# Key tiles projected ahead of query tiles in a neighbourhood-attention stage, one key tile placed between first scores and first turns, and two early activation-table loads

### What does this kernel compute?

```python
def neighbourhood_attention(hl, hc, w_qkv, rpb, w_o, want_ctx):
    qkv = hl @ w_qkv                      # latent q, k, v on a 16 x 64 grid
    kv_c = hc @ w_qkv[:, D:]              # context k, v; context has no queries here
    def row_block(r):                     # 8 rows x 16 columns of neighbours
        s_win = (jnp.einsum('bhqd,bhrqcd->bhqrc', q_r, k_win).astype(jnp.float32) * scale
                 + bias[None].astype(jnp.float32))
        s_ctx = jnp.einsum('bhqd,bkhd->bhqk', q_r, k_ctx).astype(jnp.float32) * scale
        p = jax.nn.softmax(jnp.concatenate([s_win, s_ctx], axis=-1), axis=-1)
        return einsum(p_win, v_win) + einsum(p_ctx, v_ctx)
    o = lax.map(row_block, jnp.arange(rows))
    return o.transpose(...).reshape(B, S, D) @ w_o
```

### What was edited?

Tile order is now keys first (K 512, K 512, K 256, Q 512, Q 512). The projection's panels are split in the matching order. Pair 0's key loads are issued once its key tiles are stored, its query loads after its query tiles. The third tile of pair 1 (K 256) is multiplied whole, in bank 6, between the first four scores and the first turns; its fill of pair 0 is dropped, and the next tile takes 8 groups of 3 matmuls there. In the other pairs the chunks of the last three tiles move, and their drains go from groups 6, 11, 15, 21, 27 to 4, 10, 16, 22, 27. An activation of one column is put before the first Exp and one with Sqrt after projection step 6.

```diff
@@ -113,6 +113,7 @@
         eps_col = keep("eps_col", [P, 1])
         credit = keep("credit", [P, 4])
         silu_kept = keep("silu_kept", [P, KB])
+        warm = keep("warm", [P, 1])
         roots = keep("roots", [P, 2, BANK // P])
         spare = top[0]
 
@@ -410,8 +411,8 @@
                 return flat[:, start:start + 3 * P], 3 * P
             return tensor[:, slots[0]:slots[1] + 1:slots[1] - slots[0], :], 4 * P
 
-        QK_TILES = [(0, *tile) for tile in LAT] + [(1, *tile) for tile in ALL]
-        NQK, K_FIRST = len(QK_TILES), len(LAT)
+        QK_TILES = [(1, *tile) for tile in ALL] + [(0, *tile) for tile in LAT]
+        NQK, K_TILES = len(QK_TILES), len(ALL)
         QK_BANK, PV_BANK = 7, 6
 
         def value_bank(i, u):
@@ -420,15 +421,26 @@
 
         QK_MATMULS = 3 * KB
         FIRST_BANKS = (2, 3, 4, 5, 2, 4, 5)
+        AHEAD_BANK = 6
 
 
         def chunks(ahead, tile, group, counts):
             assert sum(counts) == QK_MATMULS
             return {group + n: (ahead, tile, sum(counts[:n]), sum(counts[:n + 1])) for n in range(len(counts))}
 
-        QK_CHUNKS = {**chunks(1, 2, 0, (5, 5, 5, 5, 4)), **chunks(1, 3, 6, (6, 6, 6, 6)), **chunks(1, 4, 11, (8, 8, 8)),
-                     **chunks(2, 0, 15, (5, 5, 5, 5, 4)), **chunks(2, 1, 21, (5, 5, 5, 5, 4))}
-        QK_DRAINED = {6: (1, 2), 11: (1, 3), 15: (1, 4), 21: (2, 0), 27: (2, 1)}
+        LATER_CHUNKS = {**chunks(1, 4, 10, (5, 5, 5, 5, 4)), **chunks(2, 0, 16, (5, 5, 5, 5, 4)),
+                        **chunks(2, 1, 22, (6, 6, 6, 6))}
+        QK_CHUNKS = {**chunks(1, 2, 0, (8, 8, 8)), **chunks(1, 3, 4, (5, 5, 5, 5, 4)), **LATER_CHUNKS}
+        FIRST_CHUNKS = {**chunks(1, 3, 0, (3,) * 8), **LATER_CHUNKS}
+        QK_DRAINED = {4: (1, 2), 10: (1, 3), 16: (1, 4), 22: (2, 0), 27: (2, 1)}
+
+        def chunk_of(i, group, reach):
+            table = FIRST_CHUNKS if isinstance(i, int) and i == 0 else QK_CHUNKS
+            return table.get(group, (reach + 1, 0, 0, 0))
+
+        def drained_at(i, group, reach):
+            first = isinstance(i, int) and i == 0 and group == 4
+            return (reach + 1, 0) if first else QK_DRAINED.get(group, (reach + 1, 0))
 
         V_BANKS = (4, 0, 1, 6, 7)
         V_FIRST = [(0, t) for t in range(8)] + [(1, t) for t in range(6)] + [(0, t) for t in range(8, TOK_TILES)]
@@ -687,16 +699,22 @@
                 sp.dma_start(bias_full[0:GRID_W, b, 1:REL], bias_dram[2 * i + b, :, 1:REL]).then_inc(bias_rows_in[b], 16)
                 sp.dma_start(bias_full[GRID_W:P, b, 1:REL], bias_dram[2 * i + b, :, 0:REL - 1]).then_inc(bias_rows_in[b], 16)
 
-            def load_heads(i, b):
-                sp.wait_ge(qk_out, 32 * NQK * (i + 1))
-                at_least(sp, s_ready, 16 * i + 8 * b - 8)
+            def load_queries(i, b):
                 for part in range(2):
                     sp.dma_start(q_st[part * DH:(part + 1) * DH, b].bitcast(F32),
                                  q_dram[part][i, b * DH:(b + 1) * DH, :]).then_inc(qk_in[b], 16)
+
+            def load_keys(i, b):
                 for part, dst in enumerate((k_hi, k_lo)):
                     for half in range(2):
                         sp.dma_start(dst[half * DH:(half + 1) * DH, b].bitcast(F32),
                                      k_dram[part][i, b * DH:(b + 1) * DH, :]).then_inc(qk_in[b], 16)
+
+            def load_heads(i, b):
+                sp.wait_ge(qk_out, 32 * NQK * (i + 1))
+                at_least(sp, s_ready, 16 * i + 8 * b - 8)
+                load_queries(i, b)
+                load_keys(i, b)
 
             def load_v(i, b):
                 at_least(sp, pv_ready, 8 * i + 4 * b - 4)
@@ -716,13 +734,13 @@
                 for dst, dram in zip((o_hi, o_lo), o_dram):
                     sp.dma_start(dst[:, pair].bitcast(F32), dram[pair]).then_inc(o_most_in, 16)
 
+            load_qk_panel(1, 1)
             load_qk_panel(1, 0)
-            load_qk_panel(1, 1)
             sp.wait_ge(bias_in, 32 * HEADS)
             sp.wait_ge(v_ready, 4 * TOK_TILES)
             load_bias(0, 0)
             load_bias(0, 1)
-            for n in range(NQK):
+            for n in range(K_TILES):
                 store_qk(0, n)
             for n in range(V_STAGES):
                 sp.wait_ge(v_out[n], 32 * len(V_ORDER) // V_STAGES)
@@ -730,12 +748,18 @@
             sp.wait_ge(hi_done[3], base["qk"][3])
             sp.wait_ge(lo_done[2], base["qk"][2])
             sp.wait_ge(lo_done[3], base["qk"][3])
-            load_heads(0, 0)
+            sp.wait_ge(qk_out, 32 * K_TILES)
+            load_keys(0, 0)
+            store_qk(0, K_TILES)
             sp.wait_ge(rest_summed, MORE_GROUPS + V_LAST)
             load_v(0, 0)
+            store_qk(0, K_TILES + 1)
+            sp.wait_ge(qk_out, 32 * NQK)
+            load_queries(0, 0)
             store_qk(1, 0)
-            load_heads(0, 1)
+            load_keys(0, 1)
             store_qk(1, 1)
+            load_queries(0, 1)
 
             def attention(i, panels=True, heads=True, queries=True):
 
@@ -1369,7 +1393,7 @@
 
             def fill(i, group, reach):
 
-                ahead, tile, lo, hi = QK_CHUNKS.get(group, (reach + 1, 0, 0, 0))
+                ahead, tile, lo, hi = chunk_of(i, group, reach)
                 if ahead > reach:
                     return
                 if lo == 0:
@@ -1399,11 +1423,13 @@
             for u in range(2):
                 for ab in range(2):
                     scores(0, u, ab)
+            qk_matmuls(1, 2, AHEAD_BANK, 0, QK_MATMULS)
             pe.wait_ge(qk_lo_done, len(FIRST_BANKS))
             pe.wait_ge(v_lo_done, 4 * TOK_TILES + 4)
             pe.wait_ge(attn_consts, 5)
             turn(0, 0, 0)
             turn(0, 0, 1)
+            pe.wait_ge(qk_lo_done, len(FIRST_BANKS) + 1)
             attention(0, 2)
             with pe.Fori(1, PAIRS - 2) as i:
                 attention(i, 2)
@@ -1790,10 +1816,10 @@
 
             for n, bank in enumerate(FIRST_BANKS):
                 qk_high(n // NQK, n % NQK, bank)
-                if n == K_FIRST - 1:
+                if n == K_TILES - 1:
+                    split_hi("qk", 1, 1)
+                if n == NQK - 1:
                     split_hi("qk", 0, 1)
-                if n == NQK - 1:
-                    split_hi("qk", 1, 1)
 
 
             def exponentials(i, u, ab):
@@ -1831,7 +1857,7 @@
                 last = reach == 0
 
                 def drain(group):
-                    ahead, tile = QK_DRAINED.get(group, (reach + 1, 0))
+                    ahead, tile = drained_at(i, group, reach)
                     if ahead <= reach:
                         qk_high(i + ahead, tile)
 
@@ -1857,11 +1883,13 @@
                         drain(group0[u] + 3)
                     if u in (2, 5) and not last:
                         phase, n = ("qk", i + 2) if reach == 2 else ("wo", 0)
-                        split_hi(phase, (u - 2) // 3, n)
+                        split_hi(phase, (5 - u) // 3, n)
+            act.activation(warm[:], eps_col[:], ACT.Exp)
             act.wait_ge(attn_consts, 5)
             act.wait_ge(qk_in[0], 96)
             exponentials(0, 0, 0)
             exponentials(0, 0, 1)
+            qk_high(1, 2, AHEAD_BANK)
             attention(0, 2)
             with act.Fori(1, PAIRS - 2) as i:
                 attention(i, 2)
@@ -1882,6 +1910,8 @@
                     at_least(act, norms[3].summed, p // SLOTS)
                     act.activation(wo_squares[:, q % (2 * SLOTS), 0:tn], residual[:, p, t0:t0 + tn],
                                    ACT.Square).then_inc(norms[3].squared, 1)
+                if p == PAIRS - 2:
+                    act.activation(warm[:], eps_col[:], ACT.Sqrt)
             for b in range(len(LAT)):
                 norm_copy(3, LAT, b)
             for b in range(len(LAT)):
@@ -2465,6 +2495,7 @@
             bias_scores(0, 1, 0)
             invert(0, 0, 1)
             bias_scores(0, 1, 1)
+            qk_low(1, 2, AHEAD_BANK)
             attention(0, 2)
             with dve.Fori(1, PAIRS - 2) as i:
                 attention(i, 2)
@@ -2705,10 +2736,10 @@
                         out_low(*before(i, u), 16 * i + 2 * u + (4 if more else 2))
                     if u in (2, 5) and not last:
                         phase, n = ("qk", i + 2) if reach == 2 else ("wo", 0)
-                        split_lo(phase, (u - 2) // 3, n)
+                        split_lo(phase, (5 - u) // 3, n)
+            split_lo("qk", 1, 1)
+            tables(0, 0)
             split_lo("qk", 0, 1)
-            tables(0, 0)
-            split_lo("qk", 1, 1)
             normalise(0, 0, 0)
             normalise(0, 0, 1)
             attention(0, 2)
```

### What did one profiled run look like?

The page is one execution under the profiler, slowest core; times in us unless marked ns, Lnnn a source line. Parts: engine busy times, 40 slices in busy tenths (PEclk is TensorE's granted clock), DMA queues, the critical chain, the costliest instruction groups (busy, mean ns, idle before and its releaser), DMA issues.

```text
span 2986.6 us, 44684 instructions
## 1 busy us (share of the span) xinstructions
PE 2846.4 (95%) x15358; PEld 2391.1 (80%) x15358; DVE 2003.1 (67%) x3125; ACT 995.1 (33%) x1719; POOL 1121.6 (38%) x785
## 2 busy tenths in 40 slices
PE   4999999999999999999998999999798999999997
PEld 2888888678788888799998888888776878888885
DVE  3776675788777777755741666666646877777777
ACT  3211111412222222255521666666613232222222
POOL 1112111124755656300011444454421475555552
PEclk8999999999999999999999999999999999999998
DMA  8122214141111111286575555556650111111111
GB/s 300 47 67 69 85 60 95 38 133 43 43 56 50 49 56 49 95 281 225 170 178 154 152 166 154 143 148 163 200 194 32 43 44 55 49 49 56 49 56 64
DMA packets 194537, 310.61 MB, mean 104 GB/s; under 512 B 71808, under 2 KB 130176, under 8 KB 194432
## 3 DMA queue, kind: packets, MB, share of 16 engines
q1 hardware_dynamic: 194432, 309.22, 33.4%
HBM read 259.87 MB, written 53.22 MB: 105 GB/s over the span
## 4 chain that ended last, share of the span: by engine, by line
PE 83%; DVE 5%; DMA 3%; issue 3%; ACT 3%; POOL 2%; SPq 1%; DVEq 0%; POOLq 0%; ACTq 0%
PE psum L1127 20%; PE psum L982 19%; PE psum L943 17%; PE psum L1308 5%; PE psum L1172 4%; PE psum L1259 4%; PE psum L970 2%; PE psum L1183 2%; PE psum L1364 2%; PE psum L1333 2%; PE psum L1347 2%; DMA o_dram<-o_st_lo 2%; PE psum L874 1%; DVE residual L2016 1%; ACT pt_hi L1813 1%
## 5 line engine op out<-in xcount | busy, mean ns | idle before, releaser
L2016 DVE SCALAR_TENSOR_TENSOR residual<-psum,modulation,residual 128x512 f32<-128x512 f32 x896 | 641.6, 730 | 393.0 <-PE psum L982 389.7
L2536 POOL TENSOR_TENSOR w_lo<-raw,w_hi 128x1024 fp32r<-128x1024 f32 x124 | 309.1, 2500 | 1070.5 <-ACT w_hi L1461 1066.0
L982 PE MATMUL psum<-prod_hi,w_hi 128*128 128x512 f32 x896 | 353.6, 395 | 21.9 <-DVE residual L2016 7.9
L1461 ACT ACTIVATE w_hi<-raw 128x1024 fp32r<-128x1024 f32 x192 | 200.2, 1057 | 445.1 <-PE psum L943 215.1
L982 PE MATMUL psum<-prod_lo,w_hi 128*128 128x512 f32 x896 | 346.5, 387 | 0.0
L982 PE MATMUL psum<-prod_hi,w_lo 128*128 128x512 f32 x896 | 345.7, 386 | 0.0
L2569 POOL TENSOR_TENSOR w_lo<-raw,w_hi 128x512 fp32r<-128x512 f32 x170 | 251.7, 1480 | 200.7 <-ACT w_hi L1613 200.7
L1127 PE MATMUL psum<-act_hi,w_hi 128*128 128x512 f32 x680 | 266.1, 391 | 6.2 <-POOL w_lo L2569 6.0
L1127 PE MATMUL psum<-act_lo,w_hi 128*128 128x512 f32 x680 | 265.1, 390 | 0.0
L1127 PE MATMUL psum<-act_hi,w_lo 128*128 128x512 f32 x680 | 264.9, 390 | 0.0
L2418 DVE TENSOR_TENSOR pt_lo<-psum,pt_hi 128x512 fp32r<-128x512 f32 (+1 forms) x224 | 145.8, 652 | 138.0 <-ACT pt_hi L1813 137.7
(11 more groups left out here) (242 smaller groups left out, 6667.1 us busy)
## 6 DMA issues: line engine op xcount, KB each, us to landing
raw<-ffn_panels SPq DMA_DIRECT2D x198, 512.0 KB, 3.3
raw<-conv_panels SPq DMA_DIRECT2D x32, 512.0 KB, 5.7
mod_in<-mod_rest SPq DMA_DIRECT2D x36, 384.0 KB, 5.5
mod_raw<-mod_panels SPq DMA_DIRECT2D x24, 512.0 KB, 9.3
more_row<-mod_panels SPq DMA_DIRECT2D x48, 256.0 KB, 2.9
rest_in<-mod_rest SPq DMA_DIRECT2D x28, 384.0 KB, 4.2
k_hi<-k_dram SPq DMA_DIRECT2D x32, 320.0 KB, 5.9
k_lo<-k_dram SPq DMA_DIRECT2D x32, 320.0 KB, 7.3
```

The lines of the kernel that those rows point to most:

```text
L982: mm = pe.matmul(psum[:, 6 + r % 2 if bank is None else bank, 0:tn], w[:, s, ob, :], h[:, t0:t0 + tn], start=(n == 0), stop=(n == 2))
L1461: act.activation(panel(w_hi, s), raw[:, s], ACT.Copy).then_inc(hi_done[s], 1)
L2016: dve.scalar_tensor_tensor(out=residual[:, ob, t0:t0 + tn], in0=psum[:, 6 + r % 2 if bank is None else bank, 0:tn], scalar=modulation[:, g ...
L2536: pool.tensor_tensor(panel(w_lo, s), raw[:, s], panel(w_hi, s), ALU.subtract).then_inc(lo_done[s], 1)
```

### How long did it take before?

| What | Before |
|---|---|
| time, median of 3 runs (lowest to highest) | 2994.58 us (2994.44 to 3002.53) |
| the profiled execution's own time; its span | 2988.57 us; 2986.6 us |
| TensorE (PE) busy over the span | 2846.4 us, 95% |
| VectorE (DVE), ScalarE (ACT), GpSimd (POOL) busy | 67%, 33%, 38% |
| chain that ended last: share of PE, of DMA | 83%, 3% |
| PE busy, granted clock, 1630 to 1640 us | 4.43 of 10 us, 0.67 |
| PE busy, granted clock, 1640 to 1650 us | 5.48 of 10 us, 0.50 |
| table load before the first Exp, at 1642.34 us | 1.28 us |
| table load before the Sqrt, at 2259.55 us | 1.28 us |
| store of a 256 KB key or query stage, issue to landing, 1790 to 1855 us | 2.7 to 3.4 us |

### What was expected?

TensorE was taken to bound the attention, busy nearly throughout. A saving of 9 us (8 at the entry, 1.2 from the early Sqrt table) nearly cancelled 9 to 10 us lost in the pairs: likeliest 2993 us, range 2980 to 3005.

### Faster or slower?

The kernel needs nearly the same time, 0.3% more.

| What | Before | After |
|---|---|---|
| time, median of 12 runs each (lowest to highest) | 2996.91 us (2988.9 to 3002.53) | 3005.06 us (2998.3 to 3010.6) |
| ratio, 95% interval | | 1.003 (1.0022 to 1.0039) |
| the profiled execution's own time; its span | 2988.57; 2986.6 us | 3010.56; 3008.6 us |

What follows compares the result with a forecast made beforehand.

Steps and rivals of the forecast that it cites:

- gain at the entry: Start of the attention, pair 0: shorter TensorE waits for keys, bias sums and probabilities were to save 8 us.
- loss in the pairs: Steady pairs: next head's load starts some 1.8 us later, costing about 1.5 us in six or seven pairs, +9 to +10 us.
- strongest rival: Steady pairs: delayed loads cost 3 us in each of seven pairs, 21 us against 9; 3007 us; chance of slower 0.23.
- the wait before the first scores: Entry: TensorE's 4.9 us wait for pair 0's keys was to lose about 4.4 us, only the query load remaining.
- early Sqrt table: Sqrt table loaded early, counted beside the entry's gain: 1.2 us saved.
- the early table load: Entry: the table load leaves the chain before the first Exp, 1.28 us, within the 8 us.
- the 256-column tile: Entry: about 2.9 us of work fills the remaining waits, though its drain brings part of one back; within the 8 us.

### Why was the prediction wrong?

The main cause of the slowdown: in every pair TensorE waits for the keys of the next pair's first head. Their load is issued after the store of the last of five projected tiles, and that tile became one of 512 columns, drained one group later. Loading these keys as soon as the key tiles are stored, with nothing else moved in the changed kernel, brought the time from 3005.06 to 2987.42 us, and no wait for keys was left. The drain's place, and not the width alone, brings the wait on: with the same wide tile drained one group earlier the loads started 1.2 us sooner, and the waits for keys in pairs 1 to 5 fell from 10.6 to 0.9 us or less. What the width does by itself was not tried.

The forecast was 2993 us, between 2980 and 3005, with no change as the likeliest outcome. (Its own terms add up to about 2995 us.) It named both effects, a gain at the entry and a loss in the pairs, and let them cancel. They don't: the entry was sized too large, the pairs too small. 3005.06 us lies just outside the range. The forecast's strongest rival came near it with 3007 us, but by luck: it wanted waits of 3 us in each of seven pairs and the whole gain at the entry, and neither came.

**The loss in the pairs, forecast 9 to 10 us: right in its mechanism, too small.** The load was to start 1.8 us later; it started 2.0 us later, on a store that went out some 0.8 us later than forecast and landed 0.7 us sooner. The wait was to be about 1.5 us in each of six or seven pairs; five of the seven measured 1.6 to 1.8 us, and pairs 2 to 5 grew by only 1.0 us each. The other two measured 4.0 and 4.3 us. In pair 1 the last store took 4.2 us from issue to the loads instead of 2.3 (why is open), and TensorE, idle for 4 us, came back at the lower clock: that pair took 71.25 us instead of 65.84. In pair 6, which has fewer fills left, 2.4 us of waiting stood before the change already, a row that the forecast left out; it took 2.8 us more. Pairs 1 to 6 lost 12.3 us, with pair 0's wait of 1.7 us on top. A wait was priced by its mean and not by its longest, and what the clock takes after a long one was left out.

**The gain at the entry, forecast 8 us: 3 to 6 us came.** From the first projection to the end of pair 0 the changed kernel saved 3.2 us, with 1.7 us of new waiting for keys inside pair 0. With the same entry and no such wait it saved 5.6 us where the keys were loaded early, and 2.7 us in both runs with the last tile drained one group earlier. The step that failed is the wait before the first scores: it was to fall by 4.4 us from 4.9, because only the query load would be left behind the last store. It stood at 4.5 us in the changed kernel and at 2.8 to 5.1 us in the three runs with the same entry. The key loads, 1.28 MB, went out ahead of the first query tile's store, as the diff has it, and the value loads right behind it: issued at 1630.94 us, the store let ScalarE take the next tile only at 1637.72 us. The record of that drain in the changed kernel:

```profile
1637.72 0.60 ACT L1814 ACTIVATE stage_hi<-psum 128x512 fp32r<-128x512 f32 x1 [9.24 <-DMA q_dram<-stage_lo]
```

So the queries came late instead of the keys. That the loads held the store is read from the order of the queue, and from the kernel before, where a query store behind key, query and value loads, issued at 1631.16 us, let ScalarE go on only at 1639.36 us; no run took the loads away there. What the forecast had right there: the early table load left the chain, and the 256-column tile filled the time in which TensorE had waited 2.5 us for the first probabilities (0.2 us after). The Trainium skill, page "ScalarE activation tables: per-element evaluation and per-set limits", section "What a function is on this engine", puts a table load at 1283 ns; the trace agrees, with 1.28 us at both places.

**The early Sqrt table, forecast 1.2 us: not seen in this pair of traces.** From the last squares to the first normalised activation it took 13.0 us before and 13.5 us after, though the load lay off the chain. TensorE's clock had fallen earlier there; the windows at the same place before, then after:

```profile
2256.00:2258.00 2.00, 1.28 (x14) 1.00 0.00 0
```

```profile
2276.00:2278.00 2.00, 2.00 (x12) 0.50 0.00 0
```

Over the runs the stretch took 13.0 and 14.3 us without the early load and 11.4 to 13.5 us with it. The 11.4 us are from the run with the last tile drained one group earlier and group 21 filled. There the granted clock stood at 1.00 for 7 us from the start of the last squares, as in the kernel before, and the stretch was 1.6 us shorter, near the forecast. That is one trace, and what the load is worth stays open.

**The rival causes.** That the rearranged fills cost the time by themselves is refuted as the main cause by the run with early key loads, which keeps all of them, took 2987.42 us and is 9 us faster than before. A share remains: with the wide tile drained one group earlier and the fills shifted to match, pairs 1 to 5 waited 0.2 us for keys in all and still took 66.55 us each against 65.8, and the kernel took 2994.38 us beside 2994.31 before. The same move without a fill in group 21, into which it put the next drain, took 3006.45 us: there the wait for keys had only changed into one of about 1.8 us for the output sum. That the entry or the key-first order costs the time is refuted by the kernel before with its steady pairs changed alone, at 3008.08 us. Not tried: the entry's loads in another order, such as the query store ahead of the keys.

### What carries over to other kernels?

Where a load waits for the last of several stores, the place of that last piece sets the start of the load: make it early, or wait for each piece with its own consumer, as the early key load does (17 us here). When such a load has no slack, price its delay by the longest wait and the clock behind it, not by the mean. And a wait that is taken away can uncover another behind it: in the group where the keys had been waited for, 1.0 us for the output sum remained once they came early, and with a wide drain moved into that group and no fill in it, about 1.8 us, which ate the whole gain until the group was filled.

### What did the runs show of the hardware?

In the changed kernel TensorE's granted clock stayed at 1.00 through waits of 1.6 to 1.8 us and stood at 0.50 in the 4 us behind a wait of 3.98 us; pair 1 was 5.4 us longer, more than the wait itself. The length of a wait does not settle it alone: with the last tile drained one group earlier and group 21 left without a fill, TensorE waited 1.78, 1.82, 1.85 and 1.86 us for the output sum in pairs 4, 2, 3 and 5, and the clock fell behind the 1.82 and the 1.86 (to 0.53 and 0.50 in a window of 2 us) and stayed at 1.00 behind the other two. The two pairs with the fall took 69.2 us, the other two 67.7: 1.5 us more.

A store that was issued among loads held its staging tile for longer. 512 KB of queries, issued between 1.28 MB of key loads and the value loads, released the next drain 6.8 us after their issue; the next such store, issued at 1639.46 us with the DMA engines 9% busy from 1638 to 1640 us, released it after 2.4 us. The Trainium skill, page "DMA: Bandwidth & Descriptors", section "Rules for kernel authors", asks that a transfer which reads what another wrote wait for the first one's completion; this kernel does so, and the trace shows that wait at 2.3 us in one steady pair and 4.2 us in another.
